# A second receptance projection ahead of RWKV's cross products, and attention projections one half step forward

**Trace summary.** How to read it: one execution, slowest core, us unless ns; L and a number is a source line. 1 busy time by engine, 2 the same in 40 slices (tenths; PEclk the granted TensorE clock), 3 DMA queues, 4 the chain that set the end, 5 groups by cost and what they waited for, 6 DMA issues and landing times.

```text
span 926.6 us, 19534 instructions
## 1 busy us (share of the span) xinstructions
PE 907.2 (98%) x8637; PEld 883.4 (95%) x8637; DVE 655.4 (71%) x780; ACT 510.7 (55%) x612; POOL 5.8 (1%) x21
## 2 busy tenths in 40 slices
PE   8999999999999999999999999999999999999997
PEld 6999999889999999999998999899899999999997
DVE  3987988775668577767779876567777674465565
ACT  4446464445644567854595663376666553455445
POOL 1000000000000000000000000000000000000000
PEclk9999999999999999999999999999999999999999
DMA  9999459774576634477534443334444666556421
GB/s 337 359 353 330 160 188 304 267 245 131 178 247 214 199 116 137 140 238 224 179 121 150 136 144 93 93 92 149 137 159 140 184 206 206 176 187 222 160 91 46
DMA packets 153559, 172.30 MB, mean 186 GB/s; under 512 B 4152, under 2 KB 137812, under 8 KB 153348
## 3 DMA queue, kind: packets, MB, share of 16 engines
q1 hardware_dynamic: 152032, 168.48, 56.1%
q10 hardware_dynamic: 1220, 2.53, 0.8%
q0 software_dynamic: 224, 0.05, 0.0%
HBM read 170.00 MB, written 1.05 MB: 185 GB/s over the span
## 4 chain that ended last, share of the span: by engine, by line
PE 67%; DVE 12%; ACT 8%; DMA 6%; issue 5%; DVEq 0%; SPq 0%; POOL 0%; POOLq 0%; ACTq 0%
PE pj L2787 54%; ACT w_hi L1069 4%; DVE w_lo L1563 3%; DVE cst_phase L1537 2%; DMA raw<-in_even_out_w_dram 2%; DMA raw<-in_ada_w_dram 2%; PE pj L2739 1%; PE pj L2713 1%; PE pj L2741 1%; PE pj L2740 1%; DMA spare<-in_even_in_w_dram 1%; DMA raw<-in_even_in_w_dram 1%; PE m_all L2477 1%; DMA raw<-in_odd_in_w_dram 1%; PE m_all L2460 1%
## 5 line engine op out<-in xcount | busy, mean ns | idle before, releaser
L1563 DVE TENSOR_TENSOR w_lo<-raw,w_hi 128x2048 fp32r<-128x2048 f32 (+2 forms) x129 | 288.0, 2236 | 139.2 <-ACT w_hi L1069 138.6
L2787 PE MATMUL pj<-h_hi,w_hi 128*128 128x256 f32 x1160 | 328.6, 283 | 0.3 <-issue 0.2
L2787 PE MATMUL pj<-h_lo,w_hi 128*128 128x256 f32 x1160 | 323.9, 279 | 0.0
L2787 PE MATMUL pj<-h_hi,w_lo 128*128 128x256 f32 x1160 | 323.8, 279 | 0.0
L1069 ACT ACTIVATE w_hi<-raw 128x2048 fp32r<-128x2048 f32 (+2 forms) x129 | 240.2, 1864 | 54.4 <-PE pj L2787 23.4
L2787 PEld LDWEIGHTS pj<-h_hi,w_hi 128*128 128x128 f32 x1160 | 217.3, 187 | 3.3 <-issue 2.1
L2787 PEld LDWEIGHTS pj<-h_lo,w_hi 128*128 128x128 f32 x1160 | 217.4, 187 | 0.4
L2787 PEld LDWEIGHTS pj<-h_hi,w_lo 128*128 128x128 f32 x1160 | 217.3, 187 | 0.2
L2787 PE MATMUL pj<-y_lo,w_hi 128*128 128x256 f32 x624 | 174.2, 279 | 0.0
L2787 PE MATMUL pj<-y_hi,w_hi 128*128 128x256 f32 x592 | 166.0, 280 | 2.0 <-DVE w_lo L1563 1.5
L2787 PE MATMUL pj<-y_hi,w_lo 128*128 128x256 f32 x592 | 165.4, 279 | 0.0
(11 more groups left out here) (433 smaller groups left out, 1140.1 us busy)
## 6 DMA issues: line engine op xcount, KB each, us to landing
raw<-in_odd_in_w_dram SPq DMA_DIRECT2D x28, 1024.0 KB, 5.3
raw<-in_w_in_dram SPq DMA_DIRECT2D x23, 1024.0 KB, 5.3
raw<-in_ada_w_dram SPq DMA_DIRECT2D x21, 1024.0 KB, 6.9
raw<-in_w_ff_in_dram SPq DMA_DIRECT2D x16, 1024.0 KB, 5.3
raw<-in_w_ff_out_dram SPq DMA_DIRECT2D x16, 1024.0 KB, 5.2
raw<-in_even_in_w_dram SPq DMA_DIRECT2D x12, 1024.0 KB, 5.2
raw<-in_even_out_w_dram SPq DMA_DIRECT2D x8, 1024.0 KB, 5.8
raw<-in_odd_out_w_dram SPq DMA_DIRECT2D x8, 1024.0 KB, 5.3
```

The lines of the kernel that those rows point to most:

```text
L1563: V.tensor_tensor(lo[:, 0:n], raw_of(u)[:, 0:n], hi[:, 0:n].bitcast(F32), ALU.subtract).then_inc(done, 1)
L2787: m = nc.tensor.matmul(to, a_, b_, start=(s == 0 and q == 0 and (fb == 0 or not together)), stop=(s == len(steps_) - 1 and q == 2), skip_g ...
```

**Old kernel.**

- median of 3 runs: 927.17 us (925.78 to 928.24)
- the profiled execution's own time: 928.4 us
- span of the profile: 926.6 us
- TensorE matmuls, busy: 907.2 us (98%)
- VectorE, busy: 655.4 us (71%)
- ScalarE, busy: 510.7 us (55%)
- share of projection matmuls (L2787) on the chain that ended last: 54%

**Task.**

```python
u = rmsnorm_2(h, mix_pre_norm[i])
z = u @ w_in[i]                      # 1024 x (attention q,k,v 2304 | RWKV r,k,v + small 1696 | gates 2048)
o_attn = dilated_attention_branch(z_attn)      # uses q, k (with rope) and v
# RWKV-7: shift, then a recurrence over the tokens
z = z + (token_shift(z) - z) * mu
r, k, v, xw, xa, xg = jnp.split(z, RWKV_SPLITS, axis=-1)
def step(state, inp):
    r_t, w_t, k_t, v_t, a_t, b_t = inp
    sa = jnp.einsum('bhvk,bhk->bhv', state, a_t)
    state = (state * w_t[:, :, None, :] + sa[..., None] * b_t[:, :, None, :]
             + v_t[..., None] * k_t[:, :, None, :])
    return state, jnp.einsum('bhvk,bhk->bhv', state, r_t)
```

**Change tried.** The second projection of the receptance, `("wr", 1)`, stands ahead of `rw_cross` and no longer behind `rw_blocks`. The first attention projection goes to where it stood, and every other one moves forward by one half step; none stands behind the last half step `(4, "t")`. The first `aq` is taken out of its bank after `rw_inputs`. The entries that split blocks explicitly (`split("hi", "wv", 1)`, `split("lo", "wv", 1)`) stay where they are.

```diff
     split("lo", "wv", 1)
     step("shift", ("wv", 0))
     second("wr", "shifted", 2304, 0)
+    second("wr", "shifted", 2304, 1)
     step("rw_cross")
     step("rw_blocks", 0)
     step("rw_blocks", 1)
-    second("wr", "shifted", 2304, 1)
     step("shift", ("wv", 1))
-
-    behind = {(0, "u"): [("aq", 0)], (0, "t"): [("aq", 1)], (1, "u"): [("aq", 2)], (1, "t"): [("ak", 0), ("vt", 0), ("vt", 1)],
-              (2, "u"): [("ak", 1), ("bkt", 0), ("bkt", 1)], (2, "t"): [("ak", 2), ("bonus", 0), ("bonus", 1)],
-              (3, "u"): [("av", 0), ("mats", 0), ("mats", 1)], (3, "t"): [("av", 1), ("mats", 2), ("mats", 3)],
-              (4, "u"): [("mats", n) for n in range(4, 8)], (4, "t"): [("av", 2)]}
+    ahead()
+
+    behind = {(0, "u"): [("aq", 1)], (0, "t"): [("aq", 2)], (1, "u"): [("ak", 0)], (1, "t"): [("ak", 1), ("vt", 0), ("vt", 1)],
+              (2, "u"): [("ak", 2), ("bkt", 0), ("bkt", 1)], (2, "t"): [("av", 0), ("bonus", 0), ("bonus", 1)],
+              (3, "u"): [("av", 1), ("mats", 0), ("mats", 1)], (3, "t"): [("av", 2), ("mats", 2), ("mats", 3)],
+              (4, "u"): [("mats", n) for n in range(4, 8)], (4, "t"): []}
...
-            catch_up(2 if (m, part) == (LEVELS - 1, "t") else len(waiting))
+            catch_up(2 if (m, part) == (LEVELS - 1, "t") else len(waiting) if m else 0)
...
             step("rw_inputs")
+            catch_up(1)
         follow(m, part)
...
-    finish(*waiting.pop())
     step("solve_w", 0)
```

**After the run.** Run time went up by 0.77%.

The changed kernel takes 935.7 us (median of 4 runs, 933.39 to 937.01) against 927.54 us for the kernel before (4 runs). The ratio is 1.0077, with a 95% interval of 1.0061 to 1.0092: by this ratio slower by 7.1 us, or 5.7 to 8.5 us; the two medians alone are 8.2 us apart. In the profile after, each line number is one higher than before: projections are L2788, the splits of low parts L1564.

The account below looks back on a forecast made before the run. The prediction took TensorE to bound the kernel, so only its idle gaps counted: +2.85 us in front and +1.36 us at the end, in sum +4.2 us, 927.17 to 931.4 us. Range 929.3 to 932.9 us.

Parts of the forecast that it names:

- the second receptance projection can't start before its low part is written: Before the cross products: VectorE writes the low part at 493.24 to 495.53 us, so the projection starts at about 495.5 us.
- the front would lose 2.85 us: From the first receptance projection to the first half step: 3.41 us lost, a wait of 0.56 us removed, net +2.85 us.
- +3.41: Ahead of the second receptance projection: TensorE idles 4.47 us instead of 1.06, so 3.41 us are lost.
- -0.56: Between block products and first half step: an attention projection now stands there and removes the wait of 0.56 us.
- only TensorE's idle gaps count: Whole change: TensorE is busy almost without a break and no matmul is added or removed, so only idle gaps matter.
- the levels in between cost nothing: Inside the levels: each half step still has one projection behind it, so nothing changes.
- the end would lose 1.36 us to the last copies: Before the solve: it waits for VectorE's and ScalarE's copies of the last half step's results, now without a covering projection: +1.36 us.
- 1.06 us of waiting: After the first receptance projection, before the change: TensorE waits 1.06 us for VectorE ahead of the cross products.

**Why the prediction was wrong.**

The direction and the waits were right, the size was not: 931.4 us was forecast, at most 932.9, and 935.7 was measured.

- That the second receptance projection can't start before its low part is written: right. The wait was put at 4.47 us and measured 4.57 us. Moving nothing but the split of that block ahead gave 928.2 us, a ratio to the kernel before of 0.9997 (0.9983 to 1.0011) in place of 1.0077. This is the main cause of the longer time: the projection was moved ahead without the split that feeds it, and VectorE writes the low part only at 495.6 us, behind the operations on the keys, 4.5 us after TensorE has run out of work.
- That the front would lose 2.85 us, the sum of the waits (+3.41 and -0.56): this is the step that failed. Its premise was that only TensorE's idle gaps count, as no matmul is added or removed. So it priced idle time by its length alone and took the matmuls behind it at their old pace. They ran at a granted clock of 0.50, and the projection took 8.17 us in place of 5.84 us, 2.3 us more, so the front lost about 5.3 us (3.5 + 2.3 - 0.56). With 38 extra matmuls put into the wait, the projection started 4.55 us behind the first one, no earlier than without them, and took 5.84 us at a granted clock of 1.00, beside the same two splits and at a DMA share of 1.00: it was the clock, not contention.
- That the levels in between cost nothing: right. From the point at which the first level and two attention projections are done to the end of the last half step the trace takes 56.1 us before (516.88 to 573.02) and 61.8 us after (522.10 to 583.94), which has one projection of 5.87 us more.
- That the end would lose 1.36 us to the last copies: right, 1.41 us. In the profile of the changed kernel the products behind it were slow as well, some 1.35 us more. With the second receptance projection put back and the end as changed, the kernel took 928.62 us, a ratio of 1.0006 (0.9995 to 1.0017). That kernel also lacks the wait of 0.56 us ahead of the first half step, so an estimate of the end's cost from its time is 0.6 + 0.56, about 1.1 us (0.1 to 2.1): the smaller part of the 7.1 us. How often its products are slow stays open; two kernels with the same waits had them fast in their profiles.

**What to carry to other kernels.**

A job moved forward to fill a wait must have its operands by then: here the filler's low part came 4.5 us after the gap had opened, and 1.06 us of waiting became 4.57. Move the work that feeds a job along with the job; with the split moved the loss vanished. Even then the kernel was no faster than the one before (ratio 0.9997), as the waits of 1.06 and 0.56 us saved in front were paid for with 1.41 us at the end, where the last copies had lost the projection that covered them. And where TensorE is the bound, price a wait of this length at its length and the slow matmuls behind it: 4.57 us of idle time cost 2.3 us more.

**What was not expected of the hardware.**

- After 4.57 us with nothing to do, TensorE's matmuls ran at a granted clock of 0.50, one every 0.21 in place of 0.12 us, for 5 us (495.74 to 500.78).
- Two waits of 1.41 and 0.82 us, with 2.2 us of small matmuls between them, were followed by a lower clock in two profiles (granted 0.70 from 588 to 592 us in the changed kernel; also with the second receptance projection put back) and by full clock in two others (TensorE kept at work in the front wait; the split moved ahead).
- Both profiles with 38 matmuls added to TensorE's stream have a break of 1.0 us some 9 us behind them, in the middle of the block products; the four profiles without them have none there. Its cause stays open.
